# The bf16 casts of the small convolution on VectorE instead of GpSimd

**Profile.** The page is one execution under the profiler, slowest core; times in us unless marked ns, Lnnn a source line. Parts: engine busy times, 40 slices in busy tenths (PEclk is TensorE's granted clock), DMA queues, the critical chain, the costliest instruction groups (busy, mean ns, idle before and its releaser), DMA issues.

```text
span 624.4 us, 11050 instructions; the slowest of 8 cores (618.7 to 624.4 us)
## 1 busy us (share of the span) xinstructions
PE 585.0 (94%) x3928; PEld 321.4 (51%) x3928; DVE 319.2 (51%) x467; ACT 305.7 (49%) x468; POOL 85.5 (14%) x129
## 2 busy tenths in 40 slices
PE   4578897999999999999999999999999999999995
PEld 1567754555555555555555555454555444444442
DVE  4256454551124293939383848478635624434443
ACT  2357674642125648484848484727995003222221
POOL 1102010000112131404131312152120000000000
PEclk9999998999999999999999999999999999999998
DMA  7999999924899453455344444259999402533352
GB/s 178 236 224 251 242 210 251 228 53 87 154 163 163 76 102 57 95 100 96 67 88 75 78 76 77 36 78 175 165 175 177 177 1 76 195 134 135 135 179 91
DMA packets 30406, 83.56 MB, mean 134 GB/s; under 512 B 11249, under 2 KB 11377, under 8 KB 26993
## 3 DMA queue, kind: packets, MB, share of 16 engines
q0 software_dynamic: 11952, 43.52, 40.7%
q1 hardware_dynamic: 18402, 39.34, 20.0%
HBM read 115.82 MB, written 10.55 MB: 202 GB/s over the span
## 4 chain that ended last, share of the span: by engine, by line
PE 70%; DVE 9%; ACT 8%; DMA 6%; issue 5%; DVEq 0%; POOL 0%; ACTq 0%; SPq 0%; POOLq 0%
PE ps L338 35%; PE ps L613 18%; PE ps L604 4%; PE ps L493 3%; DMA xs<-xp 3%; PE ps L466 3%; PE ps L329 2%; DVE hnb L890 2%; DMA win<-w_in_r 2%; DVE ip L1038 2%; ACT L765 1%; DVE ip L1033 1%; ACT xmp L765 1%; DVE xmp L1018 1%; ACT rp L760 1%
## 5 line engine op out<-in xcount | busy, mean ns | idle before, releaser
L338 PE MATMUL ps<-hnt,win 128*128 128x512 bf16 (+2 forms) x1488 | 263.9, 333 | 8.2 <-ACT hnt L652 3.6
L338 PEld LDWEIGHTS ps<-hnt,win 128*128 128x128 bf16 x1488 | 127.2, 99 | 120.3 <-issue 10.1
L848 ACT ACTIVATE jk<-ps 128x512 bf16<-128x512 f32 x32 | 19.1, 597 | 108.9 <-PE ps L613 108.6
L338 PE MATMUL ps<-hntp,win 128*128 128x346 bf16 (+2 forms) x576 | 66.1, 266 | 0.4 <-issue 0.3
L613 PE MATMUL ps<-wout,yl 128*128 128x512 bf16 x256 | 60.0, 379 | 0.0
L613 PE MATMUL ps<-wout,yc 128*128 128x512 bf16 x256 | 60.0, 379 | 0.0
L338 PEld LDWEIGHTS ps<-hntp,win 128*128 128x128 bf16 x576 | 42.9, 97 | 20.7 <-issue 0.6
L1213 POOL DMA_DIRECT2D win<-w_in_r x36 | 19.2, 534 | 197.6 <-PE ps L338 165.7
L643 ACT ACTIVATE jk<-xs 128x2048 bf16<-128x2048 f32 (+1 forms) x17 | 32.4, 1907 | 27.2 <-DMA xs<-xo 16.1
L1181 DVE TENSOR_TENSOR outt<-ps,npost 128x512 f32<-128x512 f32 x32 | 22.0, 689 | 44.8 <-ACT jk L848 44.7
L890 DVE SCALAR_TENSOR_TENSOR hnb<-xs,vecs,npre 128x2048 bf16<-128x2048 f32 (+1 forms) x17 | 40.0, 2351 | 1.8
(11 more groups left out here) (125 smaller groups left out, 706.4 us busy)
## 6 DMA issues: line engine op xcount, KB each, us to landing
win<-w_in_r POOLq DMA_DIRECT2D x36, 512.0 KB, 7.8
dg<-taps POOLq DMA_DIRECT2D x16, 640.0 KB, 7.7
xs<-xo SPq DMA_DIRECT2D x8, 1024.0 KB, 12.4
xs<-xp SPq DMA_DIRECT2D x8, 1024.0 KB, 15.3
wout<-w_out POOLq DMA_DIRECT2D x16, 512.0 KB, 14.5
xe<-xo SPq DMA_DIRECT2D x8, 1024.0 KB, 5.3
out<-outt SPq DMA_DIRECT2D x32, 256.0 KB, 2.1
vd<-v SPq DMA_DIRECT2D x8, 264.0 KB, 11.8
```

Of the source, the lines that this page charges most:

```text
L338: ins = e.matmul(out, lhsT=WIN[win_slot(q)][:, k, :], rhs=rhs(k), start=(k == 0), stop=(k == KT - 1))
L848: e.activation(out=JK2, in_=PSB[(i % 2) * 4 + dsl], func=AF.Square, accum_out=OSQ[i][:, dsl:dsl + 1]).then_inc(S.a_osq, 1)
```

**Timings so far.**

| | us |
|---|---|
| median of three runs | 627.17 (626.92 to 627.7) |
| the profiled execution | 625.91 |
| its span on the slowest core | 624.4 |
| TensorE busy with matmuls | 585.0 (94%) |
| VectorE busy | 319.2 (51%) |
| ScalarE busy | 305.7 (49%) |
| GpSimd busy | 85.5 (14%) |
| GpSimd's casts `xcbp`, 24 of them | 31.0, mean 1.293 |

**Computes.**

```python
xc = causal_depthwise_conv(x_lru, lru_conv_w[l], lru_conv_b[l])     # width 4
y_lru = rg_lru(xc, ...) * silu(g_lru)

def rg_lru(x, w_a, b_a, w_x, b_x, lam):                             # x is xc
    xh = x.reshape(bsz, t, LRU_HEADS, LRU_HEAD_DIM)
    r = sigmoid(einsum("bthi,hij->bthj", xh, w_a) + b_a)
    i = sigmoid(einsum("bthi,hij->bthj", xh, w_x) + b_x)
    log_a = -LRU_C * r * softplus(-lam)
    u = sqrt(-expm1(2.0 * log_a)) * (i * x)
    # h[t] = a[t] * h[t-1] + u[t], with a = exp(log_a)
...
y = concatenate([y_lru, y_conf], axis=-1) @ w_out[l]
h = h + rms_norm(y, post_norm_w[l])
```

**Patch.** The five casts of a block move from GpSimd's program to VectorE's. Each stands right behind the evacuation of the same piece, waits for that evacuation's semaphore, and counts up a semaphore of its own (`v_xcb` in place of `p_xcb`), on which the gate matmuls wait. Shapes, types and buffers stay as they are. GpSimd keeps its loads, in the same order. The renaming in the list of semaphores is left out here.

```diff
--- before.py
+++ after.py
@@ -470,7 +470,7 @@
             def gates(own, j, t):
                 t0, n = (OT if own else PT)[t]
                 xcb = XCBO if own else XCBP
-                e.wait_ge(S.p_xcb, chain_n(own, j, t))
+                e.wait_ge(S.v_xcb, chain_n(own, j, t))
...
@@ -1018,6 +1018,12 @@
                 e.tensor_scalar(out=(XO if own else XP)[:, t0:t0 + n], in0=PSB[chain_bank("cv", own, j, t)][:, 0:n],
                                 scalar1=vcol("lcb", j), scalar2=None, op0=ALU.add).then_inc(S.v_xc, 1)
 
+            def cast_xc(own, j, t):
+                t0, n = (OT if own else PT)[t]
+                e.wait_ge(S.v_xc, chain_n(own, j, t))
+                e.tensor_copy(out=(XCBO if own else XCBP)[:, t0:t0 + n],
+                              in_=(XO if own else XP)[:, t0:t0 + n]).then_inc(S.v_xcb, 1)
+
             def gate_in(own, j, t):
                 t0, n = (OT if own else PT)[t]
                 e.wait_ge(S.a_i, chain_n(own, j, t))
@@ -1075,7 +1081,9 @@
                 evac_xp(j, 0)
                 if j > 0:
                     evac_xc(True, j - 1, 0)
+                    cast_xc(True, j - 1, 0)
                     evac_xc(True, j - 1, 1)
+                    cast_xc(True, j - 1, 1)
                 evac_xp(j, 1)
                 if j > 0:
                     gate_in(True, j - 1, 0)
@@ -1086,10 +1094,13 @@
                 if j > 0:
                     inject(False, j - 1)
                 evac_xc(False, j, 0)
+                cast_xc(False, j, 0)
                 evac_xc(False, j, 1)
+                cast_xc(False, j, 1)
                 if j > 0:
                     scan_p(j - 1)
                 evac_xc(False, j, 2)
+                cast_xc(False, j, 2)
                 if j > 0:
                     inject(True, j - 1)
                 evac_xo(j, 0)
@@ -1105,7 +1116,9 @@
 
             evac_c(15)
             evac_xc(True, 7, 0)
+            cast_xc(True, 7, 0)
             evac_xc(True, 7, 1)
+            cast_xc(True, 7, 1)
             e.wait_ge(S.t_sq, 16)
             e.tensor_scalar(out=MU, in0=PSB[6][:, 0:128], scalar1=1.0 / DC, scalar2=None, op0=ALU.mult).then_inc(S.v_mu, 1)
             e.wait_ge(S.v_mu, 1)
@@ -1214,12 +1227,6 @@
 
             def load_wout(cc):
                 e.dma_start(out=WOUT[cc], in_=wout_d[cc * 128:(cc + 1) * 128, :]).then_inc(d_wout[cc // 4], 16)
-
-            def cast_xc(own, j, t):
-                t0, n = (OT if own else PT)[t]
-                e.wait_ge(S.v_xc, chain_n(own, j, t))
-                e.tensor_copy(out=(XCBO if own else XCBP)[:, t0:t0 + n],
-                              in_=(XO if own else XP)[:, t0:t0 + n]).then_inc(S.p_xcb, 1)
 
             def taps(g4):
                 if g4 >= 2:
@@ -1249,15 +1256,9 @@
                     taps(1)
                 load_win(q)
             for j in range(8):
-                if j > 0:
-                    cast_xc(True, j - 1, 0)
-                    cast_xc(True, j - 1, 1)
                 if j < 7:
                     taps(2 * j + 2)
                 load_win(23 + 2 * j)
-                cast_xc(False, j, 0)
-                cast_xc(False, j, 1)
-                cast_xc(False, j, 2)
                 load_win(22 + 2 * j)
                 if j == 2:
                     load_wout(0)
@@ -1267,8 +1268,6 @@
             for ci in range(8):
                 e.dma_start(out=PW[ci], in_=pw_d[ci * 128:(ci + 1) * 128, :]).then_inc(S.d_pw, 16)
 
-            cast_xc(True, 7, 0)
-            cast_xc(True, 7, 1)
             load_win(38)
             load_win(39)
             e.wait_ge(S.t_sq, 16)
```

More of the change, by code:

```diff
@@ L29 @@
 SEMS = (
-    "d_wine0 d_wine1 d_wine2 d_wine3 v_on t_t1 t_t2 v_t1 v_t2 v_one d_vd2 v_xo d_dg4 d_wout0 d_wout1 d_wout2 d_wout3 d_dg0 d_dg1 t_np v_np v_row d_x0 d_x1 d_x2 d_x3 d_vecs d_flag d_npre d_wga d_wgx "
+    "v_xcb d_wine0 d_wine1 d_wine2 d_wine3 v_on t_t1 t_t2 v_t1 v_t2 v_one d_vd2 v_xo d_dg4 d_wout0 d_wout1 d_wout2 d_wout3 d_dg0 d_dg1 t_np v_np v_row d_x0 d_x1 d_x2 d_x3 d_vecs d_flag d_npre d_wga d_wgx "
     "d_win0 d_win1 d_win2 d_win3 d_win4 d_win5 d_pw d_npost d_xe0 d_xe1 d_out0 d_out1 "
     "d_vd0 d_vd1 d_vp0 d_vp1 d_vp2 d_vp3 "
-    "p_iota p_xcb "
+    "p_iota "
     "v_set v_sd v_rs v_hb v_tr v_v v_vh v_vfix v_xp v_xfix v_xc v_i v_u v_hin v_hst v_scan v_yl v_c "
```

**After the run.**

| | before | after |
|---|---|---|
| median, us | 627.43 | 635.16 |
| lowest to highest of four runs, us | 626.92 to 630.01 | 633.49 to 636.42 |
| VectorE busy in the profiled execution, us | 319.2 | 332.7 |
| GpSimd busy, us | 85.5 | 44.6 |
| one pass (median of those in the trace), us | 30.57 | 31.81 |

The account below looks back on a forecast made before the run. TensorE, busy 29.2 of every 30 us in eight passes, bounds the kernel; its waits end a VectorE chain. 20 casts, 8.6 us, less 1.5 us is 7.1 us more: 634.3 us, range 631.0 to 638.2.

Parts of the forecast that it names:

- The prediction's main step: VectorE's run from the injection on: two casts delay the third evacuation, one more the large evacuation; three per pass, no slack.
- The price of a cast: On VectorE, each cast in the chain costs its duration, 0.10 us handover and 0.04 us lost overlap: 0.29 to 0.63, likeliest 0.43 us.
- The sum: Six passes with three casts and the last with two: 20 casts, 8.6 us, less GpSimd's 1.5 us wait, is 7.1 us.
- the second wait: TensorE's wait for ScalarE's gate tanh, behind the large evacuation: to grow by one cast more than the first wait's two.
- the own half's casts: Two casts per pass, standing where VectorE and ScalarE wait later anyway; not counted among the three that cost time.
- The way to the other side: Waits put down to the evacuation are really for GpSimd's casts and go, 3.5 us in all: 623.7 us; faster 0.05.

Follow-up runs that it names:

- a second copy on VectorE: Against the kernel before, GpSimd keeps its casts, which the gates read; VectorE also copies most pieces into a spare tile nobody reads: 639.39 us, ratio 1.0198.

**Why the prediction was right.**

**The main cause.** The prediction's main step was that three casts per pass go into a chain of VectorE work without slack, and it held. The change puts three of its five casts per block into the run of VectorE work that decides when TensorE may go on, in seven of the eight passes over a block of 128 channels. That run begins when ScalarE's square root is done and goes without a gap through the injection (the product with that square root), the evacuations of the small convolution, both scans and the gate products to the evacuation of the large convolution. Before, TensorE waited at the end of two stretches of it, 0.34 us for the third evacuation of the half before and 0.43 us for ScalarE's gate tanh (the step that reads the gate matmul's result and so frees its bank), and idled hardly anywhere else in the stage. So there was no slack, and the three casts came through in full: a pass went from 30.57 to 31.81 us. With the first two of these casts alone on VectorE a pass took 31.36 us and the kernel 632.28 us; with the third alone 30.99 us and 630.21 us; with only the two casts of the own half, which stand ahead of a place where VectorE waits for ScalarE anyway, 30.54 us and 626.9 us. The added 0.79 and 0.42 us make up 1.21 of the 1.24 us of the whole change. In the first of the eight passes, which has no scan of an earlier block, TensorE waits for none of this, and the time from its correction to the next stayed at 28.37 us.

**The price of a cast came out right, in part by luck.** The cast's duration was put between the 0.15 us of a one-element copy and the 0.49 us of a product of 348 elements; with 0.10 us of handover and 0.04 us of lost overlap that gave 0.29 to 0.63 us, and 0.43 us was chosen within it. No row then showed such a cast on VectorE, and no reason for that value was given. The trace shows 0.34 us, a start 0.10 us behind the evacuation, and 0.45 us added to the run. The Trainium skill, "VectorE: DVE Perf Modes", section on the TRN2 errata, gives a fixed term of about 150 cycles at 0.96 GHz, and its tier table (section "The perf-mode tier table") puts a float32 copy in SBUF at twice the basic rate; an estimate from that page is (173 + 150) / 0.96 = 336 ns for 346 elements and, in the same way, 423 ns for 512. The trace agrees with 343 and 427 ns, although input and output differ in type here.

**The sum was a little low, in the last pass.** 20 casts less the 1.5 us for which TensorE had waited for GpSimd gave 7.1 us; 7.7 us were measured. (The range on record, 631.0 to 638.2 us, is that of the sum, 631.5 to 638.3 us, but for its edges.) By the traces six passes brought 7.6 us, about the 7.7 us that 18 casts at 0.43 us give. But the last pass, which was to save 0.6 us (two casts, less the 1.5 us), cost 0.4 us: the 1.5 us for the cast went, and a wait of 1.73 us for the third evacuation came in its place. The old stall had hidden a wait for that evacuation, since TensorE came 1.49 us late to the bank. With the own casts alone on VectorE the stall was gone, and 0.6 us of waiting for the evacuation stood there instead. With the change the evacuation comes another 1.1 us later: the two casts, and 0.18 us in which VectorE stood ahead of the scan, for which the profile names no cause.

**Where the second wait appears was wrong.** The third cast was to lengthen the wait for the tanh, and the own half's casts were to stand where VectorE waits later anyway. In fact the tanh wait grew by only 0.2 us (0.43 to 0.61 or 0.64 us), and 0.26 to 0.30 us stand one step earlier, at the first own copy. That is no cost of the own casts, for alone they cost nothing; their evacuation starts later by the casts ahead of it, and the gate behind it is the first to see that. With the third cast alone on VectorE the same step waited 0.51 us, for GpSimd's copy. The total of the two is about the third cast's price.

**The way to the other side did not come.** The strongest rival in the prediction held that the waits put down to the evacuation were really for GpSimd's casts and would go with them, for 623.7 us. With the first two casts moved from GpSimd to VectorE the wait grew from 0.34 to 1.16 us per pass instead, so the name in the trace was right.

**What to carry to other kernels.**

Before moving work onto an engine that is half idle, find the run of its instructions that ends in the bottleneck engine's next wait: VectorE was busy for 51% of the span and still had no slack for 1.2 us per pass, while 0.86 us elsewhere in the same pass were free. Here an instruction inside such a run cost its duration and its handover in each of these passes. An idle engine that did the copy beside the run was worth more than a faster engine inside it: GpSimd's casts took 1.29 us in the mean, VectorE's 0.34, and the slow ones were nearly free.

**What the runs showed of the hardware.**

GpSimd and VectorE hold each other up, and in these traces the one that began second took longer. Before, a GpSimd cast of 346 elements that began 0.22 us after VectorE's product of 1,024 elements (285.09 and 284.87 us) took 1.33 us, where the shortest such cast took 0.47 us, and the product took its usual 1.22 us. With a second copy on VectorE the order turned: VectorE's copy began first and took its 0.34 us, GpSimd's cast began 0.03 us behind it and took 0.64 us, and the product began 0.23 us behind the cast and took 1.49 us. The one long wait of before, 1.49 us in the last pass, is the same thing: GpSimd's two casts began at 403.75 us, just behind the scan, and were done only at 406.69 us.

```profile
403.71 2.28 DVE L1038 TENSOR_TENSOR_SCAN ip<-rp,ip 128x1024 f32<-128x1024 f32 x1
403.75 2.94 POOL L1221 CAST xcbp<-xmp 128x348 bf16<-128x348 f32 x2 [2.87 <-DVE xmp L1018]
...
406.52 0.31 PE L476 MATMUL ps<-xcbp,wga 128*128 128x348 bf16 x1 [1.49 <-POOL xcbp L1221]
```

The Trainium skill, "SBUF — State Buffer", section "SBUF: two separate sides", says that VectorE instructions in a two-port mode or with two SBUF inputs and GpSimd share a port pair, and that whoever starts first keeps it for the whole instruction. These runs agree in who waits. Ending this brought the change hardly any gain (the scan's 0.06 us per pass, and the one wait of the last pass, which another replaced), because in the kernel before it was nearly always GpSimd that waited, and TensorE waited for GpSimd only that once.
